# First mixer of a two-layer hybrid decoder: who splits the late weights, when heads are turned, and what the mLSTM values wait for

### What does this kernel compute?

```python
def mlstm_diff_mixer(h, positions, w_in, gate_bias, conv_w, mlstm_norm, lam_vecs, diff_norm, w_out, layer_idx):
    m_qk, m_v, m_o, m_gates, d_q, d_k, d_v = jnp.split(h @ w_in, idx, axis=-1)
    m_qk = jax.nn.silu(causal_depthwise_conv(m_qk, conv_w))
    ...
    hm = mlstm_chunkwise(heads(m_q) * MLSTM_HEAD_DIM ** -0.5, heads(m_k), heads(m_v), i_pre, f_pre)
    hm = rmsnorm(hm.transpose(0, 2, 1, 3), mlstm_norm).astype(h.dtype)
    hm = hm * jax.nn.sigmoid(m_o.reshape(B, S, MLSTM_HEADS, MLSTM_HEAD_DIM))
    ...
    hd = diff_attention(dq, dk, dv, lam)      # softmax map 0 - lam * softmax map 1, times v
    hd = rmsnorm(hd, diff_norm) * (1.0 - lam_init)
    merged = jnp.concatenate([hm.reshape(B, S, MLSTM_WIDTH), hd.reshape(B, S, DIFF_WIDTH)], axis=-1)
    return merged @ w_out
```

### Which lines change?

The last six rests move from GpSimd to VectorE, behind the attention's weighted sum of the same step; from step 14 on the two splits of a group stand in two steps (j % 4 of 2 and 3) instead of one. Attention heads are turned at block a = 7, 11, 15 instead of 6, 10, 14, and the last head between the scores and the values of the first mLSTM head. `gates_b` and `gate_rows` move from steps 1 and 2 to step 4, behind that step's split. mLSTM values wait for a new semaphore that is raised when VectorE has copied the values before out of PSUM, and no longer for the gated head; VectorE's part is cut in two, with the product for head h + 2 between normalisation and gate.

```diff
             if j > ATT0:
-                return [2 * group + 2, 2 * group + 3] if j % 4 == 3 else []
+                return [2 * group + 2] if j % 4 == 2 else [2 * group + 3] if j % 4 == 3 else []
...
                 else:
-                    pe.wait_ge(ml_normed, h)
+                    pe.wait_ge(ml_taken, h)
...
-                if j == 6:
+                if j == 8:
                     gate_cols_T()
...
-                if a >= 6 and (a - 6) % 4 == 0:
-                    att_finish_T((a - 6) // 4)
+                if a >= 7 and (a - 7) % 4 == 0:
+                    att_finish_T((a - 7) // 4)
...
                 if h + 1 < H:
                     ml_score(h + 1)
+                if h == 0:
+                    att_finish_T(H - 1)
                 ml_values(h)
...
+            def diff_merge(h):
+                act.wait_ge(att_fT, h + 1)
+                act.activation(mergedD[:, h, :], ps[:, FT_BANK[h], :], ACT.Copy, scale=g_diff_s[:, 0:1]).then_inc(
+                    diff_merged, 1)
...
-                if j == 8:
+                if j == 10:
                     act.wait_ge(ucol_ready, 1)
...
-                if a >= 6 and (a - 6) % 4 == 0:
-                    h = (a - 6) // 4
...
+                if a >= 7 and (a - 7) % 4 == 0:
+                    diff_merge((a - 7) // 4)
...
                     ml_weights(h + 1)
-                if h:
+                if h == 0:
+                    diff_merge(H - 1)
+                else:
                     ml_merge(h - 1)
...
             for j in range(ATT0 + 19):
-                for u in split_at(j) if j < ATT0 else ():
-                    rest_weights(0, u)
+                if j < ATT0:
+                    for u in split_at(j):
+                        rest_weights(0, u)
...
-                if j == 1:
+                if j == 4:
                     gates_b()
-                if j == 2:
                     gate_rows()
-                if j == 7:
+                if j == 9:
                     dve.wait_ge(rowsT_done, 1)
...
                     att_combine(a)
+                if j >= ATT0:
+                    for u in split_at(j):
+                        rest_weights(0, u)
...
-                link(ins)
+                ins.then_inc(ml_taken, 1)
+                dve.wait_ge(ml_taken, h + 1)
                 link(dve.tensor_tensor(ml_q[:, :], hm, hm, ALU.mult))
                 dve.tensor_reduce(hn[:, H + h, :], ml_q[:, :].rearrange("p (i e) -> p i e", e=HD), AX_X,
                                   ALU.add).then_inc(head_ss, 1)
+            def ml_gate(h):
+
+                hm = ml_h[:, h % 2, :]
                 dve.wait_ge(head_rstd, H + h + 1)
...
-            ml_weighted(0)
+            for h in range(2):
+                ml_weighted(h)
+            dve.wait_ge(ogate_ready, TT)
             for h in range(H):
-                if h + 1 < H:
-                    ml_weighted(h + 1)
-                if h == 0:
-                    dve.wait_ge(ogate_ready, TT)
                 ml_normalise(h)
+                if h + 2 < H:
+                    ml_weighted(h + 2)
+                ml_gate(h)
...
             for j in range(1, 27):
-                for u in split_at(j) if j >= ATT0 else ():
-                    pool.wait_ge(w_high, u + 1)
-                    w, low, high = weights_of(0, u)
-                    pool.tensor_tensor(low, w, high, ALU.subtract).then_inc(w_split, 1)
```

More of the change, by code:

```diff
@@ L338, in build @@
         ml_num = sem("ml_num")
+        ml_taken = sem("ml_taken")
         ml_normed = sem("ml_normed")
@@ L1255, in _ @@
                     att_exps(a)
-                if a >= 6 and (a - 6) % 4 == 0:
-                    h = (a - 6) // 4
-                    act.wait_ge(att_fT, h + 1)
-                    act.activation(mergedD[:, h, :], ps[:, FT_BANK[h], :], ACT.Copy, scale=g_diff_s[:, 0:1]).then_inc(
-                        diff_merged, 1)
+                if a >= 7 and (a - 7) % 4 == 0:
+                    diff_merge((a - 7) // 4)
                 if j == EARLY:
```

### What did one profiled run look like?

The page is one execution under the profiler, slowest core; times in us unless marked ns, Lnnn a source line. Parts: engine busy times, 40 slices in busy tenths (PEclk is TensorE's granted clock), DMA queues, the critical chain, the costliest instruction groups (busy, mean ns, idle before and its releaser), DMA issues. The chain is left out here.

```text
span 1262.8 us, 17352 instructions
## 1 busy us (share of the span) xinstructions
PE 1042.1 (83%) x5929; PEld 706.7 (56%) x5930; DVE 451.3 (36%) x916; ACT 292.4 (23%) x483; POOL 241.0 (19%) x435
## 2 busy tenths in 40 slices
PE   2889989887796699999887299999966989789860
PEld 1789867764554455656543277775544546445430
DVE  3742366524335332222222724431362322222214
ACT  3413356553000121111112522210001211111111
POOL 2120220302100233222221100000002332232212
PEclk9999999887898799999999599999977999999995
DMA  8022302342215399999994713326054999999925
GB/s 220 2 67 77 99 27 67 134 161 106 83 51 214 128 402 403 410 399 409 388 382 155 238 51 100 117 104 263 39 228 137 388 403 397 404 409 390 376 77 200
DMA packets 93196, 274.77 MB, mean 218 GB/s; under 512 B 18570, under 2 KB 57610, under 8 KB 68556
## 3 DMA queue, kind: packets, MB, share of 16 engines
q1 hardware_dynamic: 79612, 252.19, 52.8%
q0 software_dynamic: 9856, 16.94, 3.9%
q10 hardware_dynamic: 3664, 4.76, 1.1%
HBM read 263.75 MB, written 25.03 MB: 229 GB/s over the span
## 5 line engine op out<-in xcount | busy, mean ns | idle before, releaser
L691 PE MATMUL ps<-ring,work 128*64 128x256 f32 (+1 forms) x1984 | 265.3, 397 | 51.5 <-DMA ring<-in_moe_w_down 42.4
L691 PEld LDWEIGHTS ps<-ring,work 128*64 128x64 f32 (+1 forms) x1984 | 170.3, 149 | 132.1 <-issue 72.9
L818 PE MATMUL ps<-hT_r,ring_r 128*128 128x512 f32 x512 | 168.5, 406 | 4.3 <-DVE work_r L1353 2.4
L1491 DVE TENSOR_TENSOR work<-work,ps 128x256 f32<-128x256 f32 x64 | 26.9, 421 | 322.4 <-ACT work L1077 322.4
L708 PE MATMUL ps<-ring,work 128*64 128x512 f32 (+1 forms) x496 | 131.6, 603 | 0.0
L818 PE MATMUL ps<-ring_r,hT_r 128*128 128x256 f32 x640 | 118.5, 287 | 3.9 <-DVE ring_r L1359 3.6
L818 PEld LDWEIGHTS ps<-hT_r,ring_r 128*128 128x128 f32 x512 | 99.4, 194 | 30.2 <-issue 4.8
L1955 POOL DMA_INDIRECT pair_rows<-work,half_now x57 | 58.0, 1017 | 259.5 <-issue 259.5
L1082 ACT ACTIVATE work<-ps 128x1024 f32<-128x1024 f32 x64 | 65.5, 1024 | 173.1 <-PE ps L708 170.6
L818 PEld LDWEIGHTS ps<-ring_r,hT_r 128*128 128x128 f32 x640 | 100.9, 194 | 4.5 <-issue 4.3
L818 PE MATMUL ps<-ring_r,x_sb_r 128*128 128x256 f32 x320 | 91.2, 285 | 0.0
(11 more groups left out here) (250 smaller groups left out, 1179.0 us busy)
## 6 DMA issues: line engine op xcount, KB each, us to landing
ring<-in_moe_w_gate SPq DMA_DIRECT2D x62, 1024.0 KB, 14.4
ring<-in_moe_w_up SPq DMA_DIRECT2D x62, 1024.0 KB, 17.6
ring<-in_moe_w_down SPq DMA_DIRECT2D x62, 1024.0 KB, 16.7
ring<-in_ab_w_in SPq DMA_DIRECT2D x14, 1024.0 KB, 8.0
ring<-in_c_w_in SPq DMA_DIRECT2D x24, 512.0 KB, 6.3
work<-pair_rows SPq DMA_DIRECT2D x8, 1024.0 KB, 7.9
x_sb<-in_x SPq DMA_DIRECT2D x8, 512.0 KB, 5.1
ring<-in_ab_w_out SPq DMA_DIRECT2D x2, 2048.0 KB, 10.3
```

The source lines that it names most:

```text
L691: mm = pe.matmul(o.rearrange("s (g f) -> s g f", g=2), xt[:, k, 0:SMALL if small else CAP], rhs, start=(k == 0), stop=(k == KT - 1))
L818: mm = pe.matmul(out, a, b, start=(k == 0 and n == 0), stop=(k == KT - 1 and n == 2))
L1491: dve.tensor_tensor(hid_v.rearrange("p (f c) -> p f c", f=FT), sil_v.rearrange("p (f c) -> p f c", f=FT), ps[:, bank, :].rearrange("p (f g ...
```

### How long did it take before?

| what | value |
|---|---|
| time, median of three | 1264.22 us (1263.54 to 1264.48) |
| profiled execution: its time, its span | 1264.59 us, 1262.8 us |
| TensorE busy, share of the span | 1042.1 us, 83% |
| VectorE, ScalarE, GpSimd busy | 451.3, 292.4, 241.0 us |
| granted TensorE clock over the span | 0.924 |
| 60 to 90 us: TensorE busy, clock | 26.23 of 30 us, 0.94 |
| 90 to 120 us: TensorE busy, clock | 29.70 of 30 us, 1.00 |
| 120 to 150 us: TensorE busy, clock | 29.70 of 30 us, 1.00 |
| 180 to 200 us: TensorE busy, clock | 14.58 of 20 us, 0.83 |
| 200 to 220 us: TensorE busy, clock | 20.00 of 20 us, 1.00 |
| 220 to 240 us: TensorE busy, clock | 14.59 of 20 us, 0.83 |
| 240 to 260 us: TensorE busy, clock | 20.00 of 20 us, 1.00 |
| a matmul of the projections, 128x512, mean | 406 ns |
| the 20 matmuls of the first mLSTM head's values | 2.40 us |

### Did it help?

Run time went down by 0.75%.

The changed kernel takes 1255.18 us, median of four (1253.15 to 1256.63), against 1264.33 us before (1263.54 to 1264.48): a ratio of 0.9925, 95% interval 0.9909 to 0.9941. That is 9.2 us faster. The forecast was 1242 us, between 1235 and 1251: the direction was right and the size was not.

The account below looks back on a forecast made before the run. TensorE was taken to set the time in the first mixer, through its stops and the slow clock after each. Gains of 14.5 + 1 - 3 + 5.4 + 5 = 23 us, 1 us held back, gave 1242 us, range 1235 to 1251.

Parts of the forecast that it names:

- Direction: Whole kernel: chance 0.92 of faster by over 0.2%, 0.04 within 0.2%, 0.04 slower.
- Gate rows: Second projection group's wait behind 9 us on VectorE: a 3.6 us stop and about 1.8 us of clock go, 5.4 us gained.
- mLSTM part: mLSTM tail: rounds of three heads go from about 10 to 7.5 us, first values start about 2 us later; 5 us net.
- Attention part: Attention steps: two TensorE stops behind GpSimd's late splits go, 10.5 + 4 = 14.5 us, plus 1 and minus 3 us.
- late turns: Three attention steps where a split precedes a convolution on VectorE: following turn some 1.2 us late, 3 us back.
- the first pair of splits: Attention steps, first two late weight splits: the shorter of two waits for the weighted sum, 1 us gained.
- The rival outcome: Attention steps: VectorE the slow link, six splits (13.7 us) exposed, 2 us clock each; 1264 or 1269 us; slower: chance 0.04.

### Why was the prediction wrong?

**Direction, right.** The change was forecast to be faster, and is, by 9.2 us (ratio 0.9925, 0.9909 to 0.9941); forecast were 22 us.

**Gate rows, right.** Forecast: a stop of 3.6 us and 1.8 us of clock go, 5.4 us. The traces draw apart by 5.4 us at that place, and the clock from 60 to 80 us went from 0.91 to 1.00. TensorE has no stop in that stretch any more, so the rotary step that they now delay cost nothing. No run took this part out alone.

**mLSTM part, right in size.** Forecast: 7.5 instead of 10 us for three rounds, less 2 us because the last attention head is turned in between, 5 us net. The stretch from VectorE's first mLSTM product to the output projection went from 38.5 to 34.0 us: from the values of the first head to those of the last 28.1 to 21.0, with the first values 2.6 us later behind the product. With only the order of these rounds put back the kernel took 1260.58 us, 5.4 us more than the changed one. The turn in between costs 2.3 us by its own stretch, and with it alone put back the kernel took 1251.11 us, 4.1 us less; how much of the rest comes from spells at half clock that ended sooner in that execution is open. Gate rows and the three rounds together, without the turn in between, gave 13.0 us (1264.41 to 1251.39), where 12.9 were forecast.

**Attention part, wrong; it is nearly the whole miss.** The step that failed: the forecast saw that GpSimd's splits hold up VectorE's multiply of the head by its norm and that TensorE's two stops of 5.3 us end with that multiply. It took from this that both stops go, with 2 us of clock each, and that 3 us come back in late turns: a net 12.5 us, with 1 us for the first pair of splits. With the whole attention part undone the kernel took 1251.39 us, 3.8 us less than the changed one, and with all of it but the last head's turn in place 1251.11 us. So moving the late splits and turning the heads a step later are worth nothing that these runs can tell from zero, where 12.5 us were forecast. The main cause is that the multiply was one link of a chain through VectorE that sets the pace of such a step: with the change it takes 13.6 us where TensorE's own work takes 8.4, so TensorE still stops, and a spell at half clock still follows. Only the first pair of splits paid: from the maxima of block 2 to those of block 3 the lead over the kernel before grew from 6.5 to 7.7 us. The cause has two halves.

The step that starts with the norm and the two behind it show both. Each figure is the time from VectorE's maxima of one attention block to those of the next, in us, at the first of the two places (blocks 5 to 8):

| kernel | with the norm | next | next | sum | TensorE's stops |
|---|---|---|---|---|---|
| before | 15.7 | 9.2 | 8.6 | 33.4 | 5.27 |
| attention part put back | 15.7 | 8.4 | 8.6 | 32.6 | 5.3 |
| changed | 13.6 | 10.5 | 10.3 | 34.4 | 1.61 and 3.33 |
| changed, late splits on GpSimd | 15.8 | 10.5 | 10.9 | 37.2 | 3.81 and 2.83 |
| changed, last four splits left out | 11.4 | 10.5 | 11.3 | 33.2 | 2.64 |
| the same, two norms left out too | 8.1 | 8.6 | 8.9 | 25.7 | none |

The change makes the first step 2.1 us shorter and the two behind it 3.1 us longer.

*The chain through VectorE, not the multiply alone, sets when TensorE goes on.* The multiply was the link that stood last before TensorE resumed, and the trace names only that one. Behind it VectorE still had a convolution, maxima and a weighted sum to do before the next turn. From weighted sum to weighted sum, TensorE's own work takes 8.4 us. The chain took 15.7 us before, 13.6 in the changed kernel, 11.5 without the split, and without split and norm it kept up with TensorE, at 8.2. It is not all VectorE's work: of the 13.6 us VectorE waits 1.43 for GpSimd's root and 2.44 for ScalarE's exponentials, and of the 11.5 us without the split it works only 7.6, less than TensorE's 8.4, and still TensorE stops. The change took 4.3 us out of this stretch (the multiply from 4.98 to 0.69 us) and put a split of 2.29 us in, and a second one in the next stretch. TensorE stopped 1.61 and 3.33 us ahead of the next values and turn instead of 5.27 us ahead of the head's turn. I had counted the splits against the steps behind them but not the norm, which follows the first split in the same step, and so took the slack from a step without either.

*A shorter stop does not shorten the spell at half clock behind it.* The 2 us for the clock was read from stops of 5.3 us and taken away with them. But before, about half of what the slow clock cost lay in the shadow of VectorE's chain. VectorE ended the next weighted sum at 194.22 us, and TensorE turned it at 195.37. With the 4.9 us of work at half clock done at full clock, TensorE would have come there at about 193.0 us (an estimate) and would have stopped again.

```profile
193.60 0.62 DVE L1704 SCALAR_TENSOR_TENSOR work<-work,att_s 128x384 f32<-128x384 f32 x1
195.37 0.49 PE L899 MATMUL ps<-ident,work 128*128 128x128 f32 x3
```

In the changed kernel TensorE worked at the lower of its two levels (1.2 GHz) from 184.5 to about 192.6 us (granted 0.50 from 184 to 192 us, 0.92 from 192 to 196), before from 186.3 to about 191.2 (0.60 from 188 to 192). With the last four rests left out it stopped only 2.64 us and then worked at half clock from 182.4 to about 192.7. Counting half of the slow time as lost, the first such place costs 4.9 + 4.1 = 9.0 us in the changed kernel, 5.3 + 2.4 = 7.7 before, and 2.6 + 5.2 = 7.8 with the last four rests left out. With the attention part put back the stop is 5.3 us again and the half clock behind it lasts only from 180.3 to 183.4 us, which makes 6.8. Only when the norms were left out as well did both go: granted clock 1.00 from 180 to 240 us, and an output projection 13.5 us sooner for 5.3 us less of stops. So at this place stops of 2.6 to 5.3 us in all cost 7 to 9 us, not in proportion to their length, and the change moved the stops of two such places without clearing one. Only the longest stops, 6.6 us with the late splits on GpSimd, cost clearly more: by the sums of the table 11.5 us. What decides how long a spell lasts stays open. The page "TensorE: Matmul & The Clock Gate" of the Trainium skill says, under "What's actually happening", that the point of the transition varies, by about half a microsecond, with where the first matmul lands. That it varies these traces bear out, but by more: the changed kernel and the one with the last head's turn put back, with the same schedule up to 232 us, got the full clock back at 237.0 and 233.7 us.

**The rival outcome, right in kind.** The forecast named VectorE as the slow link of the attention steps, all splits exposed, as the way to a slower kernel, at 1264 to 1269 us. Its mechanism came true in the steps behind two of the norms, and cost the gain of that part, not more. The other parts held, which is why the kernel is still faster. The range was too narrow for a sum in which 12.5 us rested on a single reading.

**GpSimd or VectorE.** With the late rests alone back on GpSimd the kernel took 1258.51 us, 3.3 more. The move itself was thus right for this order of turns: a split of 4.61 us on GpSimd made a VectorE multiply of 0.69 us take 5.09, and on VectorE the split costs 2.29. The later turn was not: with the splits still on GpSimd it made the three steps of the table 37.2 us long instead of 33.4, though splits one a step instead of two came with it. The section "Optimizing Scalar/DVE Operations" of the page "Perfetto Trace Analysis" in the Trainium skill warns that moving work between these two may not help, as they share a read port of the SBUF; the stretched multiply agrees. VectorE's operation that reads PSUM kept its 0.74 us beside a split of GpSimd in the kernel before.

### What carries over to other kernels?

Before a wait is booked as a gain, follow the chain behind the link that ends it over a whole period, with the waits for other engines in it: here 13.6 us through VectorE, GpSimd and ScalarE against 8.4 of TensorE. Where the chain is longer, the stop only moves to the next handover. VectorE's busy time alone would not have told: 7.6 of 11.5 us in the kernel without the split, where TensorE still stopped. Price TensorE's stops by count more than by length: cutting those of two places from 4.9 to 2.6 us each brought 3.3 us at the maxima of block 12, removing what was left brought 15.4 there. Work that has to go on VectorE belongs in periods where its chain has time, which in this kernel are the steps without a convolution, where the first pair of splits on VectorE did not stop TensorE.

### What did the runs show of the hardware?

A TensorE stop of 2.64 us was followed by some 10 us of work at half clock, and one of 5.27 us by some 5 us (3 us in another kernel with the same stop), so the slow spell was longer behind the shorter stop. A subtraction of two 128x2048 SBUF operands took 2.29 us on VectorE and 4.61 on GpSimd, and while GpSimd ran it a 0.69 us VectorE multiply with both operands in the SBUF took 5.09. A 128x2 VectorE operation with one tensor operand in the SBUF took 3.74 us instead of 0.17 beside such a split, and one of 128x512 that reads PSUM was not held (0.74 us). The stretch from the output projection to the end of the first expert stage took 372.2 us in one kernel and 376.3 in another over the same instructions, which can hide 4 us of a gain made before it.
